# Trunk layer with PEER on one core: POOL makes the input tiles' low parts and the chunk output factors, DVE convolves all of the third tile, the first norm's sums alternate with modulation pairs

## The diff under test

POOL takes over all twelve low parts of the input projection, and between them the four parts of FO, from a negated copy of the C matrices; DVE makes neither. The stores and loads of u are spread between POOL's low parts. DVE makes all 31 taps of the third conv tile; PE's 64 tap products and 16 joining products for it, and ACT's four copies, go. DVE's reciprocals of the first norm come ahead of the first products of XR, and the rest of XR after the norm's low parts. ACT squares four of the eight x tiles before the sine of the state angles instead of after it.

```diff
@@ vector engine (DVE), in program order
+            link(dve.memset(tstat[:], 1.0))
             dve.wait_ge(s_par, 16)
...
-            for r in range(L + 1):
+            dve.tensor_copy(PR[:, :, :, 0], PW[:, :, :, L]).then_inc(s_PW, 1)
+            for r in range(1, L + 1):
                 last = dve.tensor_copy(PR[:, :, :, r], PW[:, :, :, L - r])
...
             dve.wait_ge(s_const, 1)
+            reciprocals("rms1", D)
             dve.tensor_tensor(XR[:, :, 0:L, :], pw[0], bb[0], ALU.mult)
             tt(xt, pw[1], bb[1], ALU.mult)
-            tt(XR[:, :, 0:L, :], XR[:, :, 0:L, :], xt, ALU.subtract)
...
-            link(dve.memset(tstat[:], 1.0))
-            reciprocals("rms1", D)
+            dve.wait_ge(s_rb, RSTD["rms1"])
+            modulations(0)
+            gain(0, SC1)
...
+            apply_norm("rms1", h1, SH1)
+            dve.wait_ge(s_h1s, 1)
...
+            for q in range(KD):
+                h1_low(q)
+
+            dve.tensor_tensor(XR[:, :, 0:L, :], XR[:, :, 0:L, :], xt, ALU.subtract).then_inc(s_Xr, 1)
             for g2 in range(2):
...
-            def first_splits(q):
-                if q == 0:
-                    split_lo(FSP["in"])
-                if q == 7:
-                    split_lo(FSP["in"] + 1)
-
-            apply_norm("rms1", h1, SH1, first_splits)
...
             dve.tensor_tensor(XI[:, :, 0:L, :], pw[0], bb[1], ALU.mult)
-            split_lo(FSP["in"] + 2)
+            dve.wait_ge(s_Xr, 1)
             tt(xt, pw[1], bb[0], ALU.mult)
             dve.tensor_tensor(XI[:, :, 0:L, :], XI[:, :, 0:L, :], xt, ALU.add).then_inc(s_Xr, 1)
-            split_lo(FSP["in"] + 3)
-            dve.wait_ge(s_Xr, 3)
-            for c in range(4):
-                ts = slice(4 * c, 4 * c + 4)
-                cmul([FO[:, 0, ts], FO[:, 1, ts]], powers(PW, 1, ts), over(cm, ts), xt[:, ts])
-                split_lo(FSP["in"] + 4 + c)
-            dve.tensor_scalar(FO[:, 1], FO[:, 1], -1.0, None, ALU.mult).then_inc(s_Fr, 1)
+            dve.wait_ge(s_Xr, 4)
...
-            OWN_TAPS = [0 if u == CP else CW - PT if u == CH else CW for u in range(CT)]
+            OWN_TAPS = [0 if u == CP else CW for u in range(CT)]
...
             conv_rows(0)
-            conv_taps(4, (0,))
-            split_lo(FSP["in"] + 8)
-            conv_taps(6, (0,))
-            split_lo(FSP["in"] + 9)
+            conv_taps(13, (0,))
             conv_rows(1)
-            conv_taps(4, (0, 1))
-            split_lo(FSP["in"] + 10)
-            conv_taps(6, (0, 1))
-            split_lo(FSP["in"] + 11)
+            conv_taps(13, (0, 1))
...
             conv_rows(2)
-            conv_taps(10, (0, 1))
+            conv_taps(12, (0, 1))
...
             modulations(1)
-            dve.tensor_tensor(tapd2, cw[:, CH, CW - PT:CW]..., idq..., ALU.mult).then_inc(s_tapd, 1)
...
-            dve.wait_ge(s_cpj, 2)
-            dve.wait_ge(s_cv, tapped_at[CH])
-            dve.tensor_tensor(cv[:, CH, 0:TP], ps[:, 7, :], cv[:, CH, 0:TP], ALU.add).then_inc(s_cv, 1)
-            tiles_tapped[CH] = sum(taps) + 1
             s5_rows(2)
@@ GpSimd (POOL); split_lo and load_chunk_rows stand there already
+            ft = S[:, 0]...[:, 0:4 * L * SQ].rearrange("p (t m q) -> p t m q", t=4, q=SQ)
+            ncm = S[:, 1]...[:, 0:2 * ST * SQ].rearrange("p (a t q) -> p a t q", a=2, q=SQ)
+
+            def output_factors(c):
+
+                ts = slice(4 * c, 4 * c + 4)
+                pr, pi = [PW[:, a, ts, 1:1 + L]...broadcast_to([P, 4, L, SQ]) for a in (0, 1)]
+                cr, ci, nr, ni = [m4[:, a, ts]...broadcast_to([P, 4, L, SQ]) for m4 in (cm, ncm) for a in (0, 1)]
+                for o, u, v in ((FO[:, 0, ts], (pr, cr), (pi, ni)), (FO[:, 1, ts], (pr, ni), (pi, nr))):
+                    pool.tensor_tensor(o, u[0], u[1], ALU.mult)
+                    link(pool.tensor_tensor(ft, v[0], v[1], ALU.mult))
+                    link(pool.tensor_tensor(o, o, ft, ALU.add))
+
+            pool.wait_ge(s_small, 16 * NSMALL)
+            link(pool.tensor_scalar(ncm, cm[:], -1.0, None, ALU.mult))
+            pool.wait_ge(s_PW, 1)
+            output_factors(0)
+            split_lo(FSP["in"], hlm)
+            output_factors(1)
+            split_lo(FSP["in"] + 1, hlm)
+            output_factors(2)
+            split_lo(FSP["in"] + 2, hlm)
+            output_factors(3)
+            pool.memset(S[:, :, :, 0:1], 0.0).then_inc(s_Fr, 1)
             for t in range(CT):
+                if t:
+                    split_lo(FSP["in"] + t + 2, hlm)
                 pool.wait_ge(s_uev, t + 1)
                 pool.dma_start(ud..., uT[:, t, 0:TP]).then_inc(s_ush, 16)
                 pool.dma_start(usd..., uT[:, t, TP:T]).then_inc(s_ush, 16)
-            pool.wait_ge(s_ush, 16 * 2 * CT)
-            pool.wait_ge(s_const, 1)
-            for i in range(L + 2):
-                load_chunk_rows(i)
+            for w in range(CT + 2, 3 * CT):
+                split_lo(FSP["in"] + w, hlm)
+                for i in LOAD_AFTER.get(w, ()):
+                    load_chunk_rows(i)
@@ ScalarE (ACT)
-            act.wait_ge(s_trig_in, 1)
-            act.activation(K[:, 12:14, :], K[:, 10:12, :], ACT.Sin).then_inc(s_trig, 1)
...
             act.wait_ge(s_xl, 16 * KD)
-            squares("rms1", x, KD)
+            squares("rms1", x, EARLY)
+            act.wait_ge(s_trig_in, 1)
+            act.activation(K[:, 12:14, :], K[:, 10:12, :], ACT.Sin).then_inc(s_trig, 1)
+            squares("rms1", x, KD, EARLY)
             root("rms1")
...
-            act.wait_ge(s_cp, 2)
-            for i in range(4):
-                act.activation(csum2[:, i, :], ps[:, HALF_BANKS[i], :], ACT.Copy).then_inc(s_cpe, 1)
@@ TensorE (PE)
-            pe.wait_ge(s_Xr, 3)
+            pe.wait_ge(s_Xr, 4)
...
-            pe.wait_ge(s_tapd, 2)
-            for w in range(PT):
...
-                    last = pe.matmul(ps[o:o + CQ, HALF_BANKS[i], :], tapd2[rows, w, :],
-                                     hc[rows, CH, CW - PT + w:CW - PT + w + TP], start=w < 4, stop=w + 4 >= PT)
-            last.then_inc(s_cp, 1)
...
             conv_sums(0, 1)
-            for i in range(4):
-                for c in range(4):
...
-                    last = pe.matmul(ps[CQ * c:CQ * c + CQ, 7, :], ident[:, g:g + CQ], csum2[:, i, :],
-                                     start=i == 0, stop=i == 3)
-            last.then_inc(s_cpj, 1)
```

More of the change, by code:

```diff
@@ L71 @@
 CP = CT - 1
-CH = 2
-PT = 16
 CQ = 32
@@ L93 @@
 PAIR = 16
+EARLY = 4
 def ada(pair, first, last):
@@ L217, in build @@
         csum = h1[:, CT:KD, 0:TP]
-        tapd2 = wt[:, :, :].rearrange("p t c -> p (t c)")[:, 0:PT * CQ].rearrange("p (w j) -> p w j", j=CQ)
-        csum2 = mixin[:, 0:4, 0:TP]
         MQ = (2 * L - 1) * SQ
@@ L312, in build @@
         s_Fr = sem("chunk_output_factors_ready")
+        s_PW = sem("powers_ready")
         s_prep = sem("chunk_matrix_products")
@@ L420, in root_of @@
             return ps[:, wide, 0:TP], tstat[:, P:P + TS]
-        HALF_BANKS = (3, 4, 5, 7)
         SELC = 3
@@ L465, in acc_bank @@
             return 6 - 2 * s
+        LOAD_AFTER = {7: (0, 1, 2, 3), 8: (4, 5, 6), 9: (7, 8, 9)}
         block = base.enter_context(nc.Block())
@@ L598, in _ @@
             pool.memset(U[:, :, NC:NC + 2 * TS], 0.0)
-            pool.memset(S[:, :, :, 0:1], 0.0)
             link(pool.iota(iota[:], pattern=[[1, P]], base=0, channel_multiplier=0,
@@ L609, in load_chunk_rows @@
             def load_chunk_rows(i):
+                if i == 0:
+                    pool.wait_ge(s_ush, 16 * 2 * CT)
+                    pool.wait_ge(s_const, 1)
                 if i < L:
@@ L616, in load_chunk_rows @@
                 pool.dma_start(dst, src.rearrange("g q c -> q g c")).then_inc(s_ul, 16)
+            ft = S[:, 0].rearrange("p t c -> p (t c)")[:, 0:4 * L * SQ].rearrange("p (t m q) -> p t m q", t=4, q=SQ)
+            ncm = S[:, 1].rearrange("p t c -> p (t c)")[:, 0:2 * ST * SQ].rearrange("p (a t q) -> p a t q", a=2, q=SQ)
+            def output_factors(c):
+                ts = slice(4 * c, 4 * c + 4)
+                pr, pi = [PW[:, a, ts, 1:1 + L].rearrange("p t (m o) -> p t m o", o=1).broadcast_to([P, 4, L, SQ])
+                          for a in (0, 1)]
+                cr, ci, nr, ni = [m4[:, a, ts].rearrange("p t (o q) -> p t o q", o=1).broadcast_to([P, 4, L, SQ])
+                                  for m4 in (cm, ncm) for a in (0, 1)]
+                for o, u, v in ((FO[:, 0, ts], (pr, cr), (pi, ni)), (FO[:, 1, ts], (pr, ni), (pi, nr))):
[13 more added lines that the diff above has]
+            pool.memset(S[:, :, :, 0:1], 0.0).then_inc(s_Fr, 1)
             for t in range(CT):
+                if t:
+                    split_lo(FSP["in"] + t + 2, hlm)
                 pool.wait_ge(s_uev, t + 1)
@@ L1025, in exp_exact, with reciprocals @@
                 link(dve.scalar_tensor_tensor(dst, p, 1.0, ki[:].bitcast(F32), ALU.add, ALU.mult))
+            def reciprocals(norm, width, tokens=T):
```

(67 more changed lines are left out.)

## The computation

```python
def trunk_layer(x, c, conv_buf, h0_re, h0_im, lp):
    sh1, sc1, g1, sh2, sc2, g2 = jnp.split(ada_mod(c, w_ada, b_ada), 6, axis=-1)
    h = modulate(rms_norm(x, norm1_g), sh1, sc1)
    z = h @ w_in                                  # 1024 -> a 512, gate 512, u 512
    hc = a * jax.nn.sigmoid(gate)
    hc, new_buf = causal_depthwise_conv(hc, conv_buf, conv_w, conv_b)     # width 31
    hc = jax.nn.silu(layer_norm(hc, conv_ln_g, conv_ln_b))
    hs, hT_re, hT_im = s5_mixer(u, h0_re, h0_im, ...)   # 32 groups x 64 complex states, then GLU
    x = x + g1 * (concatenate([hc, hs]) @ w_out)
    h2 = modulate(rms_norm(x, norm2_g), sh2, sc2)
    x = x + g2 * peer_ffn(h2, peer_w_q, peer_keys, peer_u, peer_v)
```

## Baseline

| | before |
|---|---|
| median of 3 runs | 1756.22 us (1754.37 to 1756.67) |
| the profiled execution: its own time, its span | 1754.0 us, 1752.2 us |
| PE, DVE, ACT, POOL busy | 1701.8, 1126.4, 669.8, 805.4 us |
| 0 to 40 us: PE busy, DVE busy, POOL busy | 25.28, 33.42, 5.92 us |
| 40 to 120 us: PE busy, DVE busy, POOL busy | 74.66, 75.45, 10.79 us |
| 120 to 220 us: PE busy, DVE busy, POOL busy | 94.37, 85.57, 6.42 us |
| chain that ended last, share of the span | PE 90%, DVE 4%, ACT 2%, POOL 2% |

### Its profile

The page is one execution under the profiler, slowest core; times in us unless marked ns, Lnnn a source line. Parts: engine busy times, 40 slices in busy tenths (PEclk is TensorE's granted clock), DMA queues, the critical chain, the costliest instruction groups (busy, mean ns, idle before and its releaser), DMA issues.

```text
span 1752.2 us, 34387 instructions
## 1 busy us (share of the span) xinstructions
PE 1701.8 (97%) x13743; PEld 1561.7 (89%) x13743; DVE 1126.4 (64%) x3010; ACT 669.8 (38%) x1220; POOL 805.4 (46%) x683
## 2 busy tenths in 40 slices
PE   5999999999999999999999999999999999999996
PEld 2985697999999999999999999998888888888886
DVE  8989833299993766666666660166666666666654
ACT  2323433333333444444444443443333333333334
POOL 1200031345554333333333444467777777777730
PEclk8999999999999999999999999999999999999998
DMA  8554634488988787888987888689999999999971
GB/s 307 143 159 171 138 125 164 145 227 244 242 238 244 218 253 235 242 260 251 261 242 226 258 260 253 211 327 342 390 389 378 362 374 347 380 384 368 372 279 62
DMA packets 307711, 458.54 MB, mean 262 GB/s; under 512 B 27008, under 2 KB 217648, under 8 KB 305504
## 3 DMA queue, kind: packets, MB, share of 16 engines
q1 hardware_dynamic: 273648, 355.86, 64.1%
q0 software_dynamic: 33904, 100.48, 16.0%
HBM read 396.27 MB, written 127.10 MB: 299 GB/s over the span
## 4 chain that ended last, share of the span: by engine, by line
PE 90%; DVE 4%; ACT 2%; POOL 2%; DMA 1%; issue 1%; ACTq 0%; DVEq 0%; POOLq 0%
PE ps L2017 42%; PE ps L2051 25%; PE ps L1710 8%; PE ps L1996 5%; PE ps L2006 4%; POOL gathered_act L656 1%; PE ps L1642 1%; PE ps L1909 1%; DMA v_rows_ring<-v_rows,v_row_index 1%; PE ps L1964 1%; PE ps L1800 1%; POOL v_rows_ring L665 0%; PE ps L1851 0%; PE ps L1880 0%; DMA act_spill<-actr 0%
## 5 line engine op out<-in xcount | busy, mean ns | idle before, releaser
L2017 PE MATMUL ps<-h,hl 128*128 128x256 f32 (+1 forms) x6144 | 812.9, 287 | 0.0
L2017 PEld LDWEIGHTS ps<-h,hl 128*128 128x128 f32 x6144 | 758.6, 189 | 0.1
L877 ACT ACTIVATE hl<-raw 128x512 fp32r<-128x512 f32 x512 | 322.2, 630 | 683.5 <-PE ps L2017 468.6
L648 POOL TENSOR_TENSOR hl<-raw,hl 128x512 fp32r<-128x512 f32 x260 | 357.2, 1376 | 470.9 <-ACT hl L877 470.6
L2051 PEld LDWEIGHTS ps<-WH,hl 128*128 128x128 f32 x3072 | 472.3, 188 | 40.3 <-issue 38.6
L2051 PE MATMUL ps<-WH,hl 128*128 128x336 f32 x3072 | 486.8, 318 | 1.3 <-ACT actr L910 1.3
L1574 DVE TENSOR_TENSOR hl<-raw,hl 128x512 fp32r<-128x512 f32 x252 | 176.0, 699 | 206.1 <-ACT hl L877 205.0
L656 POOL DMA_INDIRECT gathered_act<-act_spill,act_index x184 | 213.8, 1162 | 62.4 <-issue 55.0
L1503 DVE TENSOR_SCALAR ohA<-ps,selT 128x128 f32<-128x128 f32 x336 | 117.2, 349 | 163.3 <-PE ps L2006 151.5
L665 POOL DMA_INDIRECT v_rows_ring<-v_rows,v_row_index x184 | 181.5, 987 | 82.5 <-issue 50.1
L1504 DVE TENSOR_SCALAR ohB<-ps,selT 128x128 f32<-128x128 f32 x336 | 134.9, 402 | 0.0
(11 more groups left out here) (305 smaller groups left out, 1266.3 us busy)
## 6 DMA issues: line engine op xcount, KB each, us to landing
raw<-in_u SPq DMA_DIRECT2D x128, 512.0 KB, 6.3
v_rows<-in_v SPq DMA_DIRECT2D x128, 512.0 KB, 5.8
raw<-in_v SPq DMA_DIRECT2D x128, 512.0 KB, 7.5
act_spill<-actr SPq DMA_DIRECT2D x128, 260.0 KB, 3.1
raw<-in_w_ada SPq DMA_DIRECT2D x64, 512.0 KB, 4.4
gate_spill<-stage SPq DMA_DIRECT2D x21, 1024.0 KB, 7.3
hring<-act_spill SPq DMA_DIRECT2D x128, 168.0 KB, 6.0
gbp<-gate_spill SPq DMA_DIRECT2D x16, 1344.0 KB, 8.4
```

Source lines behind the costliest of these rows:

```text
L648: pool.tensor_tensor(hl[:, n % 2, 1, c], raw[:, n % NRAW, c], hl[:, n % 2, 0, c].bitcast(F32), ALU.subtract).then_inc(s_wlo, 1)
L877: act.activation(hl[:, n % 2, 0, c], raw[:, n % NRAW, c], ACT.Copy).then_inc(s_whi, 1)
L2017: last = pe.matmul(ps[:, 2 * (m % 2) + h, 0:b - a], hl[:, m % 2, w, q * P:(q + 1) * P], h2[:, r, q, a:b], start=q == 0 and (w, r) == (0, 0 ...
```

## Timing with the edit

Change in run time: +0.99%.

The kernel after takes 1772.79 us (median of 4 runs, 1772.29 to 1773.08), the kernel before 1755.3 us in the same comparison: 1.0099 times as long, 95% interval 1.0084 to 1.0114, or 17.5 us slower. The profiled execution took 1772.29 us, with a span of 1770.5 us. The range forecast was 1752 to 1766 us.

A forecast was written before the change was run, and what follows sets the result against it. The prediction took PE to set the end almost everywhere, with POOL the limit up to the fourth input tile. A 6 us loss there less 2 us at the centring made 4 us slower, 1760 us, range 1752 to 1766 us.

The forecast's parts named there:

- The front: Up to PE's first input product: squares first let PE start about 3 us earlier, 3.5 us taken overall, product near 40 us.
- POOL's queue: POOL's work between first and fourth low parts, about 32 us: third input tile near 59 us, fourth some 6 us late.
- Behind the fourth tile: Rest of the input projection: POOL needs under 5 us a tile against PE's 5.8, so nothing more lost or won back.
- The convolution: Around 200 us: PE loses 4.46 us of taps and 3.6 of joins, waits for DVE's taps; centring about 2 us earlier.
- the first term: The 6 us in the sum: PE's fourth input tile comes some 6 us late, and all behind it.
- the second: The 2 us subtracted in the sum: the convolution's centring, at 206.94 us before, comes about 2 us earlier.

## Review

### Why the direction was right and the size wrong

The main cause: the output factors FO on POOL. With FO made by no engine (its values left out) the changed kernel takes 1758.2 instead of 1772.8 us, 14.6 us less, where the whole change cost 17.5 us. Of the 14.6 us, 8.7 remain when POOL runs memsets of about the same length instead (1767.0 us): POOL is occupied between the tiles' low parts, for which PE waits, and PE runs at its lower clock for some us after such a wait. The other 5.8 us come from what POOL reads: DVE and POOL hold each other up while both read SBUF. The forecast had the first of these and put the second at nothing.

Point by point:

- The front was to gain 3.5 us, with the first input product near 40 us. It came at 46.39 us instead of 43.63. This step failed. The forecast priced DVE's operations by rows in which POOL did nothing: 128x16 products took 0.98 instead of 0.17 us beside the first part of FO, the first norm's reciprocals came at 34.57 us (29.14 with only the squares and the reciprocals moved, on the kernel before), and three short operations ahead of the norm's scaling took 4.3 us instead of 0.7 behind POOL's first low part. Moving the squares and the reciprocals alone gained nothing (1755.15 us, ratio 1.0001, interval 0.9992 to 1.0010), since DVE then had other work queued until 41.3 us, which the change puts behind the norm. With the change's whole order and no FO on POOL the first product came at 42.27 us (memsets instead), 43.72 (no FO) and 44.22 (FO on DVE); in each of these one short DVE operation still took 2.3 us beside POOL's first low part. Without that it would have come at about 40.1 to 42.2 us (an estimate, each time less 2.1 us), a gain of 1.4 to 3.5 us, so the forecast was the most that this order could give. The modulations' transposes, which the front also waits for, start at 36.45 to 38.47 us in these three executions.
- POOL's queue was to leave the third input tile near 59 us and put the fourth 6 us late, at 71 to 72 us. They came at 67.44 and 78.65, 8.1 and 13.5 us late. The step itself stood: with memsets of about the same length they came at 59.64 and 71.54 us, so close partly by luck, since a part was priced at 8 us and took 7.0 to 7.4, and the low parts took a little more than priced. What was missing was the holding up, 7.1 us at the fourth tile, of which 2.6 were there when the first low part ended (42.73 against 40.12 us with memsets): DVE's low parts of the normed input took 11.73 instead of 5.38 us, and POOL's operations were stretched in turn (a part of FO 9.3 instead of 7.0 us, one low part 3.69 instead of 2.39).
- Behind the fourth tile nothing more was to be lost. 6.2 us were (13.5 late there, 19.7 at the end of the projection). One wait is seen that was not there before: 2.44 us ahead of the tenth tile for rows that DVE writes only behind 13 taps, twelve of which took 13.45 us, 1.12 each instead of 0.78, beside POOL's low parts. The rest, 3.9 us, is PE's clock: for the same products PE was busy 58.16 us, against 54.22 before. After the waits of 3.90 and 2.44 us it was granted 0.50 of full speed (1.2 GHz) for about 5 and 3 us, where the kernel before held 1.00 (2.4 GHz) throughout; the first four products of the fourth tile took 1.23 us instead of some 0.65 to 0.75.
- The convolution was to give back 2 us, with DVE's taps ending near 203.5 us on the old clock. They ended at 223.6, 203.9 if the 19.7 us are taken off, so the wait was foreseen. Counted from the end of the input projection the centring came 1.1 us earlier; PE's wait of 4.25 us for the last tap was followed by a slower product (4.74 instead of 3.67 us; the granted clock was 0.54 from 223.7 to 227 us), and nothing was left. With PE's 16 taps put back the kernel took 1773.4 us, the same. Done alone on the kernel before, where fewer taps run ahead of the scan, the move costs 4 us (1759.18 us, ratio 1.0025): DVE, not PE, is the limit there.

So of the sum, 6 - 2 = 4 us, the first term was right as the queue alone and lacked what DVE and POOL cost each other (7.1 us at the fourth tile) and the 6.2 us behind it; the second came out near zero. Moving FO back to DVE while POOL keeps the low parts does not repair it (1775.6 us): FO then starts 11.7 us later than before, behind work that the change moved, four of its operations that met a low part took 2.7 to 2.8 instead of 0.69 us, and PE waited 13.3 us for the convolution's first rows. Nor does moving the first four low parts back (1770.2 us): FO on POOL alone delayed the first product to 57.04 us.

The Trainium skill, page "GPSIMD Engine Reference", section "Key points", names the contention of DVE instructions with two SBUF inputs with GpSimd. The trace agrees: the scalings that read one tensor from PSUM kept 5.34 us beside a busy POOL, and the low parts of two SBUF tensors doubled.

### What to carry to other kernels

Before moving an elementwise operation from DVE to POOL, look at what DVE does at that time: if it runs operations with two SBUF operands on the path to the end, much of POOL's time is added to DVE's rather than taken from it, and a DVE operation of 0.2 us can pay for a POOL operation of 1 us. A wait of PE costs more than its length: 3.9 us here went to the lower clock behind two waits. Order POOL's queue by who waits: a part that is needed 100 us later should not stand between two parts that PE needs next. A front or a tail that frees one engine gains only if the next engine has room there; here, with squares and reciprocals first, moving DVE's unhurried work to where it waits for PE and sharing the taps gave 0.23% together (interval 0.14 to 0.32%).

### What the runs showed of the hardware that was not expected

- A DVE product of 128x16 took 0.98 us beside POOL's products, 0.17 without; POOL's memsets of equal length mostly left such products alone, at 0.17 us between 60 and 62 us of the memset run. A 128x16 tensor_scalar did take 0.89 instead of 0.17 us beside them.
- The holding up goes both ways: POOL's 128x1024 low part, 2.39 us on its own, took up to 4.51 us beside DVE's 128x2048 products (the run with FO back on DVE).
- POOL's products with repeated (broadcast) operands were not dearer than plain ones: 1.05 us at best for 128x512, against 1.26 to 1.30 us for the plain sum.
